# One decoder step on eight cores: where the kept values of the sample are fetched, and in what order the first output units and their copies stand

**Trace summary.** One profiled execution on the slowest core, in us unless ns is written; L12 is line 12 of the kernel. 1 busy time (PEld: TensorE's weight loads), 2 busy tenths in 40 slices (PEclk: granted clock), 3 DMA queues, 4 the chain that ended last, 5 costly groups with the idle time before them and its releaser, 6 DMA issues.

```text
span 908.0 us, 17998 instructions; the slowest of 8 cores (896.6 to 908.0 us)
## 1 busy us (share of the span) xinstructions
PE 862.8 (95%) x6680; PEld 767.6 (85%) x6680; DVE 498.6 (55%) x882; ACT 385.6 (42%) x738; POOL 52.5 (6%) x94
## 2 busy tenths in 40 slices
PE   8779999998999998898999999999999988999997
PEld 6775885896799675577989999999999768999997
DVE  5799877799521575642576766444493622310005
ACT  3634424434632564556565555333274334110004
POOL 1000101002001403000010000000001010000000
PEclk9989999999999999999999999999999999999999
DMA  8931233204033216908435455555445056888773
GB/s 249 293 117 42 88 127 95 94 1 177 1 106 120 115 53 182 159 16 289 122 135 208 165 187 185 185 170 175 151 164 208 22 198 210 281 284 285 285 281 118
DMA packets 32899, 143.96 MB, mean 159 GB/s; under 512 B 4036, under 2 KB 16716, under 8 KB 18612
## 3 DMA queue, kind: packets, MB, share of 16 engines
q1 hardware_dynamic: 29056, 123.28, 40.5%
q0 software_dynamic: 3472, 19.36, 6.1%
q10 hardware_dynamic: 288, 0.18, 0.1%
HBM read 137.63 MB, written 12.37 MB: 165 GB/s over the span
## 4 chain that ended last, share of the span: by engine, by line
PE 75%; DVE 11%; issue 5%; DMA 5%; ACT 3%; SPq 1%; DVEq 0%; POOL 0%; ACTq 0%; POOLq 0%
PE psum L1361 8%; PE psum L1388 7%; DMA ring<-in_wall 5%; PE psum L803 4%; PE psum L1381 3%; PE psum L1377 3%; PE psum L1376 3%; PE psum L1315 3%; PE psum L1316 3%; PE psum L1318 3%; PE psum L810 3%; PE psum L920 3%; PE psum L913 3%; PE psum L916 3%; PE psum L1030 2%
## 5 line engine op out<-in xcount | busy, mean ns | idle before, releaser
L2192 DVE TENSOR_TENSOR ring_lo<-ring,w_hi_ring 128x2048 fp32r<-128x2048 f32 x38 | 87.0, 2292 | 71.1 <-ACT w_hi_ring L1501 70.6
L1501 ACT ACTIVATE w_hi_ring<-ring 128x2048 fp32r<-128x2048 f32 x38 | 72.5, 1910 | 26.9 <-DMA ring<-in_wall 26.9
L1361 PE MATMUL psum<-region_bm,ring 128*128 128x136 f32 x640 | 76.6, 283 | 3.1 <-ACT region_bm L1771 3.1
L1361 PEld LDWEIGHTS psum<-region_bm,ring 128*128 128x128 f32 x640 | 76.1, 193 | 3.5 <-issue 3.5
L1315 PE MATMUL psum<-x_parts,w_hi_ring 128*128 128x264 f32 x288 | 72.5, 288 | 1.9 <-DVE ring_lo L2192 1.9
L1316 PE MATMUL psum<-x_parts,ring_lo 128*128 128x264 f32 x288 | 71.8, 284 | 0.0
L1376 PE MATMUL psum<-hid_parts,w_hi_ring 128*128 128x264 f32 x256 | 63.0, 285 | 0.0
L1377 PE MATMUL psum<-hid_parts,ring_lo 128*128 128x264 f32 x256 | 63.0, 284 | 0.0
L1388 PE MATMUL psum<-region_h,ring 128*128 128x136 f32 x512 | 59.5, 279 | 0.0
L1388 PEld LDWEIGHTS psum<-region_h,ring 128*128 128x128 f32 x512 | 59.4, 190 | 0.0
L1315 PEld LDWEIGHTS psum<-x_parts,w_hi_ring 128*128 128x128 f32 x288 | 54.2, 188 | 2.6 <-issue 2.5
(11 more groups left out here) (497 smaller groups left out, 1956.5 us busy)
## 6 DMA issues: line engine op xcount, KB each, us to landing
ring<-in_wall SPq DMA_DIRECT2D x107, 1024.0 KB, 6.1
out_kept_a<-in_cache_a POOLq DMA_DIRECT2D x1, 4064.0 KB, 12.5
region_h<-in_xT SPq DMA_DIRECT2D x3, 1024.0 KB, 20.7
s_ca<-region_ca POOLq DMA_DIRECT2D x1, 2304.0 KB, 7.2
region_h<-in_kt_seen POOLq DMA_DIRECT2D x1, 2304.0 KB, 14.1
region_ca<-in_v_seen POOLq DMA_DIRECT2D x1, 2304.0 KB, 12.6
ring<-s_k SPq DMA_DIRECT2D x16, 128.0 KB, 6.4
ring<-s_ca SPq DMA_DIRECT2D x4, 512.0 KB, 9.2
```

The source lines that it names most:

```text
L1361: mm = pe.matmul(outs[m][:, 0:OWN], W[m][:, k, cols_of(m % 2)], X[:, k, 0:OWN], start=k == 0, stop=k == KC - 1)
L1501: act.activation(high_part(h), ring[:, (h % RING) * HALF:(h % RING + 1) * HALF], ACT.Copy).then_inc(w_hi.by(h), 1)
L2192: dve.tensor_tensor(W_LO[:, h % RING], whole, high_part(h).bitcast(F32), ALU.subtract).then_inc(w_lo.by(h), 1)
```

**Starting point.**

| what | value |
|---|---|
| median of 3 runs | 912.9 us |
| the profiled execution | 909.57 us, span of the slowest core (core 3) 908.0 us |
| spans of the 8 cores | 896.6 to 908.0 us |
| mean granted clock of TensorE by core | 0.985 to 0.992 |
| TensorE busy | 862.8 us (95%) |
| VectorE busy | 498.6 us (55%) |
| ScalarE busy | 385.6 us (42%) |
| chain that ended last | TensorE 75%, VectorE 11%, issue 5%, DMA 5%, ScalarE 3% |
| ring load of 1,024 KB | x107, median 6.1 us from issue to landing |
| fetch of the kept values, 2,304 KB | x1, 12.6 us from issue to landing |

**Computes.**

```python
def mixer_ab(h, prm, j, kv_bufs, h0):
    z = h @ prm['w_in_ab'][j]
    ...
    for g, (win, dil) in enumerate(DILATED):
        ...
            kseq = jnp.concatenate([buf[:, 0].astype(k.dtype), k], axis=1)
            vseq = jnp.concatenate([buf[:, 1].astype(v.dtype), v], axis=1)
            o, m, l = gathered_attn(q, kseq, vseq, n_past, dil, win // dil)
    ...
    out_a = (num / den[..., None]).reshape(n, t, D_A)
    y, h_last = s5_scan(...)
    zb = jax.nn.gelu(y)
    out_b = zb * jax.nn.sigmoid(zb @ prm['w_glu'][j].astype(jnp.float32) + prm['b_glu'][j].astype(jnp.float32))
    mix = jnp.concatenate([out_a, out_b], axis=-1).astype(h.dtype) @ prm['w_out_ab'][j]
```

**Modification.** The kept values go to other places in on-chip memory: the first eight blocks to the region that held the keys of the second group (`region_ub`), the ninth to the region of the first group's keys (`region_k0`). They are fetched by two transfers issued once the last scores are made, where one transfer was issued once the last weighing was. The wait for the last weighing stays ahead of the transfer behind it. TensorE's first four output units no longer go through the helper `first_split_units` (its other uses stay). Their products of k 0 to 3 with all three parts run first, for units 0 and 1 and then for units 2 and 3, followed by k 4 to 7 for all four. ScalarE copies `so` ahead of the high part of `out0.0`, and `mix_hi` of k 0 to 3 ahead of the high part of `out0.1`. VectorE copies `sot` ahead of the low part of `out0.0`, and makes `mix_lo` of k 0 to 3 ahead of the low part of `out0.1`. The sum of the work is the same.

```diff
--- before.py
+++ after.py
@@ -351,7 +351,7 @@
         QB = cut.take(3 * P).rearrange("p (g j c) -> p g j c", g=3, j=4)
         KSN = cut.take(3 * 4 * NS).rearrange("p (g j c) -> p g j c", g=3, j=4)
 
-        V_SEEN = tiles(region_ca[:, :], 9)
+        V_SEEN = [tiles(region_ub[:, :], 8)[:, b] for b in range(8)] + [region_k0[:, 0:512]]
         cut = Cut(region_bm)
         SS = cut.take(SSA)
         MASK_SA, MASK_PAST2 = mask_room[:, 0:PAST2_AT], more[:, 0:SSA - PAST2_AT]
@@ -735,8 +735,9 @@
 
             pool.wait_ge(out_done, 16 * stored)
             pool.wait_ge(made.sem, made.at(("sb", len(STEPS_A) - 1)))
+            pool.dma_start(region_ub[:, :], a["v_seen"][:, 0:4096]).then_inc(vs_in, 16)
+            pool.dma_start(V_SEEN[8], a["v_seen"][:, 4096:]).then_inc(vs_in, 16)
             pool.wait_ge(made.sem, made.at(("o", 7)))
-            pool.dma_start(region_ca[:, :], a["v_seen"]).then_inc(vs_in, 16)
             pool.dma_start(PIN, a["p_in"][0]).then_inc(p_in, 16)
 
             def high_parts(name):
@@ -1168,13 +1169,13 @@
                 mm.then_inc(made.by(("yt", r)), 1)
             pe.wait_ge(pts_taken.sem, pts_taken.all)
             pe.wait_ge(vn_taken.sem, vn_taken.all)
-            pe.wait_ge(vs_in, 16)
+            pe.wait_ge(vs_in, 32)
             out = begin("so")
             for b in range(10):
                 for j in range(4):
                     rows, cols = slice(32 * j, 32 * j + 32), slice(j * P, (j + 1) * P)
                     if b < 9:
-                        pe.matmul(out[rows, 0:P], PTS[:, b, rows], V_SEEN[:, b, cols], start=b == 0, stop=False)
+                        pe.matmul(out[rows, 0:P], PTS[:, b, rows], V_SEEN[b][:, cols], start=b == 0, stop=False)
                     else:
                         mm = pe.matmul(out[rows, 0:P], PTS[0:96, 9, rows], VN[0:96, cols], start=False, stop=True)
             mm.then_inc(made.by(("so",)), 1)
@@ -1391,7 +1392,29 @@
                 mm.then_inc(made.by(("down", layer, m)), 1)
 
 
-            first_split_units("out", "mix", False)
+            outs = [begin("out", 0, m)[:, 0:NW] for m in range(4)]
+            for b in range(2):
+                WH, WL = split_weights(f"out0.{b}")
+                for k in range(4):
+                    pe.wait_ge(xh_made.sem, xh_made.at(("mix", k)))
+                    pe.wait_ge(xl_made.sem, xl_made.at(("mix", k)))
+                    for m in (2 * b, 2 * b + 1):
+                        pe.matmul(outs[m], WH[:, k, cols_of(m % 2)], XH[:, k, :], start=k == 0, stop=False)
+                        pe.matmul(outs[m], WL[:, k, cols_of(m % 2)], XH[:, k, :], start=False, stop=False)
+                        pe.matmul(outs[m], WH[:, k, cols_of(m % 2)], XL[:, k, :], start=False, stop=False)
+            W = [split_weights(f"out0.{m // 2}") for m in range(4)]
+            for k in range(4, KC):
+                pe.wait_ge(xh_made.sem, xh_made.at(("mix", k)))
+                for m in range(4):
+                    WH, WL = W[m]
+                    pe.matmul(outs[m], WH[:, k, cols_of(m % 2)], XH[:, k, :], start=False, stop=False)
+                    pe.matmul(outs[m], WL[:, k, cols_of(m % 2)], XH[:, k, :], start=False, stop=False)
+            for k in range(4, KC):
+                pe.wait_ge(xl_made.sem, xl_made.at(("mix", k)))
+                for m in range(4):
+                    mm = pe.matmul(outs[m], W[m][0][:, k, cols_of(m % 2)], XL[:, k, :], start=False, stop=k == KC - 1)
+                    if k == KC - 1:
+                        mm.then_inc(made.by(("out", 0, m)), 1)
             for m in range(4, KC):
                 split_unit("out", m)
             side(0, 0, range(1))
@@ -1735,12 +1758,12 @@
                 out = ready("yt", r)
                 act.activation(ZB[:, r, :].rearrange("p (b s) -> p s b", s=L_BLK), tiles(out[:, 0:NW], L_BLK), ACT.Gelu_apprx_tanh)\
                     .then_inc(z_made.by(r), 1)
-            split_to(HALF_AT["out0.0"][0])
             out = ready("so")
             act.activation(so, out[:, 0:P], ACT.Copy).then_inc(so_taken, 1)
-            split_to(HALF_AT["out0.1"][0])
+            split_to(HALF_AT["out0.0"][0])
             act.wait_ge(sot_taken, 1)
             mix_hi(range(4))
+            split_to(HALF_AT["out0.1"][0])
             for m in range(4):
                 out = ready("glu", m)
                 if m >= 2:
@@ -2305,15 +2328,15 @@
                     dve.scalar_tensor_tensor(XL[:, k, :], XW[:, k, :], G[:, 0, gain, k:k + 1], XH[:, k, :].bitcast(F32), ALU.mult, ALU.subtract)\
                         .then_inc(xl_made.by((name, k)), 1)
 
-            split_to(HALF_AT["out0.0"][0])
             out = ready("sot")
             for par in range(2):
                 rows = slice(64 * par, 64 * par + 64)
                 src = tiles(out[rows, 0:P], 4)[:, :, 8 * par:8 * par + 8]
                 ins = dve.tensor_copy(MIXIN[rows, 0:4, WINDOW:NW], src)
             ins.then_inc(sot_taken, 1)
+            split_to(HALF_AT["out0.0"][0])
+            mix_lo(range(4))
             split_to(HALF_AT["out0.1"][0])
-            mix_lo(range(4))
             for m in range(4):
                 dve.wait_ge(sig_made.sem, sig_made.at(("glu", m)))
                 dve.tensor_tensor(MIXIN[:, 4 + m, :], ZB[:, m, :], SG[:, m % 2, :], ALU.mult).then_inc(glu_made.by(m), 1)
```

**Predicted.** TensorE was taken to set the time around the change, except for one wait; 2.41 us of wait and 0.9 us of clock made 3.3 us, so 912.9 - 3.3 = 909.6, forecast slightly lower at 909.3 us, range 906.0 to 912.0.

**Effect.** About level: a run takes 0.23% less time than it did.

| | before | changed |
|---|---|---|
| median of 20 runs each | 912.38 us | 909.63 us |
| lowest run | 909.94 us | 908.00 us |
| ratio of the undisturbed runs | | 0.9977, 95% interval 0.9969 to 0.9986 |
| the profiled execution | 909.57 us | 909.50 us |
| its slowest core | core 3, 908.0 us | core 4, 908.0 us |

In some executions some cores show a mean granted clock of 0.96 or less and the kernel takes longer; the ratio is that of the executions without it.

A forecast was written before the change was run, and what follows sets the result against it.

The forecast's parts named there:

- the main mechanism: Kept values fetched about 17 us earlier, while DMA engines idle, so ScalarE's copy of the sample's output no longer awaits out0.0's weights.
- The wait for the copy, taken at 2.41 us: At the transpose of the sample's output, TensorE stands idle 2.41 us for ScalarE's copy; all of it goes.
- the 3.3 us of the sum: The gate ends some 3.3 us earlier, from 2.41 us of idle time and another 0.9 us; 912.9 - 3.3 = 909.6 us.
- The clock term, 0.9 us: In the gate, granted clock 0.79 follows the idle time; 24 matmuls take 7.09 us instead of 6.15, so 0.9 us returns.
- ScalarE's and VectorE's new orders and the two phases let TensorE run through: At the first output units, an attention-half phase gives time for sigmoids, gated half and out0.1's low part; no TensorE gap expected.
- all of it reaches the end: Behind the gate everything is bound by TensorE or released by it, so the whole 3.3 us should reach the kernel's end.

**Why the prediction was right, and where its sum was off.**

**The main cause.** The kept values of the sample, 2,304 KB, were fetched from 405 us on, just ahead of the weights that ScalarE had to split before it could copy the sample's output. TensorE waited for that copy 0.4 to 3.2 us, by core. Fetched from 387 us on, when the DMA engines had been nearly idle, they leave the queues free: the ring loads behind them took 8.4 to 11.6 us before and 5.6 to 8.7 us after (median of each core). With the early fetch alone, and the orders of the three engines left as they were, the stretch from the first yt transpose (the transposes of the state-space output) to the first output unit fell from 15.3 to 12.9 us on the median core. In a second session, on another chip, the cores that set the time ended at 907.4 us with it, against 909.6 before and 907.5 with the whole change.

**The time.** Forecast were 909.3 us, within 906 to 912; measured were 909.63. The direction and the main mechanism were right. The gain was too large in the forecast: 3.6 us from 912.9, where the ratio of 0.9977 gives 2.1 us (1.3 to 2.8). That the time came out closer than the gain is luck: the median of 20 runs before is 912.38 and not the 912.9 of three, and the two medians lie 2.75 us apart, more than the ratio gives.

**The wait for the copy, taken at 2.41 us, was right for the cores that count.** It is the figure of the slowest core. Over the eight cores of that trace it is 0.36, 2.81, 0.36, 2.41, 0.49, 3.16, 1.91 and 1.68 us, 1.65 in the mean. But one core of each neighbouring pair ends some 8 us behind the other, and the time of the kernel is that of such a later core. Of each pair it is also the later core that waited longer: 2.81, 2.41, 3.16 and 1.91 us, 2.6 in the mean. On these four the stretch fell from 16.1 to 13.0 us (13.2 in a second trace of the changed kernel), near the 3.3 us of the sum, though its other terms were not those forecast.

**A second wait was left out.** Ahead of the first output unit TensorE stood once more, for the first sigmoid: 0.68, 0, 0.97 and 1.50 us on the four later cores before, and nothing on the later cores of the trace after. The prediction has no term for it. Against it stands a new gap of TensorE inside the gate (four units of products, the last three of them between the two waits): 1.28 us on three of the later cores after and 0.46 on the fourth, absent before. In the mean of the four, 0.8 us of waiting went and 1.1 us came. An estimate from these means and from the clock on one of the four (below, 0.4 us in the mean) is 2.6 + 0.8 + 0.4 - 1.1 = 2.7 us of the 3.0 by which the stretch fell.

**The clock term, 0.9 us, was wrong.** The prediction read the clock of 0.79 as the price of the wait. In windows of 2 us before, core 3 and then core 5 (third figure from the end: granted clock):

```profile
427.00:429.00 2.00, 2.00 (x7) 1.61 (x6) 1.62 (x3) 0.70 (x1) 0.00 (x0) 0.61 0.56 238
429.00:431.00 2.00, 2.00 (x6) 1.51 (x6) 0.68 (x1) 2.00 (x4) 0.00 (x0) 0.54 0.06 25
```

```profile
427.00:429.00 2.00, 0.97 (x5) 0.90 (x6) 1.28 (x1) 0.78 (x2) 0.00 (x0) 1.00 0.98 397
429.00:431.00 2.00, 2.00 (x11) 1.71 (x10) 1.29 (x3) 1.72 (x1) 0.00 (x0) 1.00 0.41 172
```

Core 3 was granted close to the lower level (1.2 GHz) after a wait of 2.41 us. Core 5 kept 2.4 GHz after one of 3.16 us, and so did the six others. Over the nine traces TensorE stood longer than 2.3 us in this stretch seven times, and the clock fell at three of them. A term that one core of eight shows is no term of the sum. Its size was off too. The same 24 gate products, core 3 and then core 0 before:

```profile
426.49 7.25 PE L803 MATMUL psum<-region_q,ring 128*128 128x264 f32 x24
```

```profile
424.05 5.57 PE L803 MATMUL psum<-region_q,ring 128*128 128x264 f32 x24
```

The slow clock cost core 3 about 1.7 us there. The prediction had taken three times the 2.05 us of a group of 8, or 6.15 us, and 24 in a row take 5.57. In return core 3 was the one core without a wait for the first sigmoid.

**That ScalarE's and VectorE's new orders and the two phases let TensorE run through** held only in part. Alone, with the fetch left late, the orders took 1.1 us out of the stretch of the median core; the wait for the first sigmoid was then up to 3.3 us. On top of the early fetch they take another 0.0 to 0.2 us. In the stretch, the two parts are largely two remedies for one wait and do not add; at the end of the kernel this is shown in one session of two. The two phases (the first four output units first with the attention half of their input, then with the rest) are worth 0.55 us of the stretch within the new orders (13.45 us without, 12.9 with), which repairs what putting the copies ahead of the splits costs: the low part of the second weight half comes later. A wait of 0.3 to 0.6 us for the first sigmoid stayed on three cores (up to 0.7 us on six in a second trace): all four banks are taken ahead of the first output unit, and the fourth is read last by the first sigmoid. With two of them taken only ahead of the second phase it was gone on every core, and the median stretch was 12.4 us.

**That all of it reaches the end** held only in part. On the later cores 3.0 us were won in the stretch, 2.4 were left at the first `up` unit and about 2.1 in the measured time. Over all eight cores it is 2.0 and 1.5 us, because from the first output unit on the cores took 29.7 us instead of 29.2. On the slowest core a load of 9.16 us for up0.0 held ScalarE, with the copies of the last output units queued behind it, and TensorE stood 2.1 us. Whether the change makes such late loads more frequent isn't settled: over 29.5 us there took one core of eight before, and six of sixteen in the two traces of the changed kernel.

**What to carry to other kernels.**

Read a wait on every core before it goes into a sum, and weigh it by the cores that set the time: here the later core of each pair waited 1.9 to 3.2 us and the other 0.4 to 1.7. Follow the chain to the next wait as well, since the one that goes can be followed by another or uncover one. When a copy waits behind work that needs a late transfer, ask first whether another transfer can leave the queue: moving one fetch into an idle stretch took 2.4 us out of the median core's stretch, a new order of three engines' work 1.1 us. Look too at what comes behind: banks that are taken all at once, and evictions queued behind a weight split, turn a late transfer into a wait of TensorE.

**What the runs showed of the hardware.**

With the wait for the copy gone, TensorE shows a gap inside the gate for which the profile has no releaser, always between the same two units (the second and the third): 1.28 us on cores 0, 2, 5 and 7 of the changed kernel, 0.46 on core 4 and 0.18 on core 1. It was absent before and at most 0.43 us with the early fetch alone. It reached 2.10 us in the second trace of the changed kernel and 2.38 us on one core of the kernel that takes two banks late:

```profile
424.45 1.95 PE L804 MATMUL psum<-region_q,ring 128*128 128x264 f32 x8
428.77 4.57 PE L804 MATMUL psum<-region_q,ring 128*128 128x264 f32 x13 [2.38 <-issue]
```

The only wait of the program there is for a bank, and that had been read some 5 us earlier. The gap costs 0.4 us of the stretch in the trace after, since the four cores with 1.28 us took 13.1 us where the others took 12.7, and 1.2 us on the core with 2.10 us (13.9).

The traces point to a late block of instructions. The DMA queues on core 0 after, from 421 to 429 us (packets, MB, share of 16 engines), moved one block for the instruction queue beside weight loads at a share of 76.1%:

```profile
q1 hardware_dynamic: 283, 2.05, 76.1%
q8 instruction: 1, 0.02, 0.7%
```

That block lies in the window from 425.60 to 426.50 us, and TensorE starts again at 427.90, 1.4 us behind it:

```profile
q8 instruction: 1, 0.02, 6.1%
```

```profile
427.90 3.72 PE L804 MATMUL psum<-region_q,ring 128*128 128x264 f32 x16 [1.28 <-issue]
```

Worked out from the packets' times for all eight cores of the nine traces, 34 of 72 show the gap, and each of the 34 ended 1.0 to 1.6 us behind the end of a block of 16,384 bytes. On 37 of the other 38 the block had ended at least 1.26 us before the third gate unit started, on the last 0.87 us. Before the change it had ended 3.0 to 4.6 us ahead on the four later cores, where TensorE stood for the copy meanwhile: the gap was not seen then because a longer wait covered it. The profile doesn't say to which engine a block goes, and no run moved the block, so the cause is inferred from the times and not shown.

The Trainium skill, "Runtime: NRT & Kernel Launch", section "Instruction fetch mechanics", says that each engine's instruction memory is refilled in blocks of 16 KiB by a DMA queue of its own. The trace agrees in the size of 16,384 bytes.

One more thing was not expected: two neighbouring cores end about 8 us apart in nearly every execution, with either of them ahead (before: 900.6 and 909.2 us in the mean of 58 pairs of both sessions), and with the change they still do (899.6 and 907.5 us in 27 pairs). In the trace before, the fetch of the kept values also took longer on the later core of each pair: 11.8, 12.6, 11.4 and 11.1 us, against 10.2, 9.6, 10.3 and 10.5 on the others.
